# One conversion per weight tile group instead of two in a split-precision matrix pipeline, with tiles 0 and 1 of the second phase swapped

### Which function is being tuned?

```python
def spatial_gating_layer(x, norm_g, w_in, v_norm_g, w_s, b_s, w_out):
    h = rms_norm(x, norm_g)
    u, v, z = jnp.split(h @ w_in, 3, axis=-1)          # (512, 2048) @ (2048, 12288)
    u = jax.nn.gelu(u)
    v = rms_norm(jax.nn.gelu(v), v_norm_g)
    ...
    mixed = jnp.einsum('gts,bcsgd->bctgd', w_causal, v) + b_s.T[None, None, :, :, None]
    y = u * mixed * jax.nn.silu(z)
    return y @ w_out                                    # (512, 4096) @ (4096, 2048)

def forgetting_attention_layer(x, norm_g, w_in, f_bias, q_norm_g, k_norm_g, w_out):
    h = rms_norm(x, norm_g)
    proj = h @ w_in                                     # (512, 2048) @ (2048, 8208)
    q, k, v, z, f_logit = jnp.split(proj, [B_WIDTH, 2 * B_WIDTH, 3 * B_WIDTH, 4 * B_WIDTH], axis=-1)
    ...                                                 # normed q and k, causal softmax with forget gates
    y = out * jax.nn.silu(z)
    return y @ w_out
```

### What does the change do?

`high` and `low` each become one instruction for the whole group of three or four tiles, with one pair of semaphores (hi1_ready, lo1_ready); `high` of step g waits until all products of step g-2 are done, and the first product of a step waits until the whole group is there. Only the first step of a unit's first phase (not in units 0 and UB) keeps two instructions, tiles 0 to 1 and 2 to 3; there ScalarE signals the halves apart, and the products wait for both. In the second phase tiles 0 and 1 swap roles: the loads, the sum, and the products' tile indices. Where first_done was waited for at a unit's ends, m7_done and m4_done take its place, at the same product.

```diff
--- before.py
+++ after.py
@@ -231,13 +231,13 @@
         t2_stored = [sem("t2_stored0"), sem("t2_stored1")]
         hi1_ready = sem("hi1_ready")
         lo1_ready = sem("lo1_ready")
-        hi1_first = sem("hi1_first")
-        lo1_first = sem("lo1_first")
-        first_done = sem("first_done")
+        hi1_half = sem("hi1_half")
         step_done = sem("step_done")
         m1_done = sem("m1_done")
+        m7_done = sem("m7_done")
         m5_done = sem("m5_done")
         m6_done = sem("m6_done")
+        m4_done = sem("m4_done")
         m3_done = sem("m3_done")
         e1_ready = sem("e1_ready")
         e7_ready = sem("e7_ready")
@@ -369,13 +369,9 @@
 
             return u == 0 or u == UB
 
-        def first_tiles(a):
-
-            return a[:, 0:3:2, :]
-
-        def other_tiles(a, u, ph):
-
-            return a[:, 1:width_of(u, ph):2, :]
+        def halves_before(u):
+
+            return u - 1 if u <= UB else u - 2
 
         def width_of(u, ph):
             return 4 if first(u) == (ph == 1) else 3
@@ -532,7 +528,7 @@
                         sp.dma_start(slot[:, 0:4:3, :], k2).then_inc(loaded, 16)
                 else:
                     q = u * KP + k
-                    sp.dma_start(slot[:, 1:4:2, :], k2).then_inc(loaded, 16)
+                    sp.dma_start(slot[:, 0:4:3, :], k2).then_inc(loaded, 16)
                     sp.wait_ge(t2_stored[q % 2], (q // 2 + 1) * 16)
                     sp.dma_start(slot[:, 2, :], t2_dram[k, :, :]).then_inc(loaded, 16)
 
@@ -879,19 +875,19 @@
             act.activation(first_use[:, :], mhalf[:, 0:1], ACT.Copy)
 
             def high(u, ph, k):
-                g = step_of(u, ph, k)
-                hi, m = u_hi[:, u_of(g), :, :], raw_of(g)
+                g, n = step_of(u, ph, k), width_of(u, ph)
                 act.wait_ge(t_ready, g + 1)
                 if g == STEPS:
                     act.wait_ge(step_done, STEPS)
                 elif g == STEPS + 1:
                     act.wait_ge(tile_used, B0)
                 elif g >= 2:
-                    act.wait_ge(first_done, g - 1)
-                act.activation(first_tiles(hi), first_tiles(m), ACT.Copy).then_inc(hi1_first, 1)
-                if g >= 2 and not STEPS <= g < STEPS + 2:
                     act.wait_ge(step_done, g - 1)
-                act.activation(other_tiles(hi, u, ph), other_tiles(m, u, ph), ACT.Copy).then_inc(hi1_ready, 1)
+                if ph == 0 and k == 0 and not first(u):
+                    act.activation(u_hi[:, u_of(g), 0:2, :], raw_of(g)[:, 0:2, :], ACT.Copy).then_inc(hi1_half, 1)
+                    act.activation(u_hi[:, u_of(g), 2:4, :], raw_of(g)[:, 2:4, :], ACT.Copy).then_inc(hi1_ready, 1)
+                else:
+                    act.activation(u_hi[:, u_of(g), 0:n, :], raw_of(g)[:, 0:n, :], ACT.Copy).then_inc(hi1_ready, 1)
 
             def store_t2(u, k):
                 q = u * KP + k
@@ -974,7 +970,7 @@
                     act.wait_ge(own_stored, 16 * stores_before(u + 1))
                     act.wait_ge(cum_stored, 16)
                 act.activation(p1[:, :, :], pP, ACT.Copy).then_inc(e1_ready, 1)
-                act.wait_ge(first_done, step_of(u, 0, KP - 1) + 1)
+                act.wait_ge(m7_done, u + 1)
                 act.activation(p57[:, :, :], pX, ACT.Copy).then_inc(e7_ready, 1)
 
             def end_leave(u):
@@ -1431,7 +1427,7 @@
             def first_half(u, k):
 
                 g, one, end = step_of(u, 0, k), k == 0, k == KP - 1
-                pe.wait_ge(lo1_first, g + 1)
+                pe.wait_ge(lo1_ready, g + 1)
                 if u == 0:
                     pe.wait_ge(x1_ready, k + 1)
                 elif u == UB:
@@ -1448,10 +1444,11 @@
                     pe.wait_ge(z_ready, 2 * KP - 2)
                 elif one and u > 0:
                     pe.wait_ge(c21_ready, u)
-                product(pX, *x1(k, 0), g, 0, one, end).then_inc(first_done, 1)
+                mm = product(pX, *x1(k, 0), g, 0, one, end)
+                if end:
+                    mm.then_inc(m7_done, 1)
                 if one and u == 0:
                     turn(2)
-                pe.wait_ge(lo1_ready, g + 1)
                 if one and u > 0 and not first(u) and not first(u - 1):
                     wait_pR(u)
                     product(pR, *x1(k, a12), g, 3, one, end)
@@ -1492,13 +1489,14 @@
                     first_heads(3 * k + 1)
                 if one:
                     pe.wait_ge(e7_ready, u + 1)
-                product(pX, *x2(k, a22), g, 0, False, end, True).then_inc(first_done, 1)
+                mm = product(pX, *x2(k, a22), g, 1, False, end, True)
+                if end:
+                    mm.then_inc(m4_done, 1)
                 if last:
                     first_heads(3 * k + 2)
-                pe.wait_ge(lo1_ready, g + 1)
                 if one:
                     pe.wait_ge(e57_ready, u + 1)
-                mm = product(pY, *x2(k, t1), g, 1, False, end, True)
+                mm = product(pY, *x2(k, t1), g, 0, False, end, True)
                 if first(u):
                     if end:
                         mm.then_inc(m3_done, 1)
@@ -1848,7 +1846,7 @@
                 if ph == 0:
                     dve.tensor_tensor(m[:, 0:2, :], m[:, 0:2, :], m[:, 1:3, :], ALU.add).then_inc(t_ready, 1)
                 else:
-                    dve.tensor_tensor(m[:, 0, :], m[:, 3, :], m[:, 2, :], ALU.subtract if is_out(u) else ALU.add)\
+                    dve.tensor_tensor(m[:, 1, :], m[:, 3, :], m[:, 2, :], ALU.subtract if is_out(u) else ALU.add)\
                         .then_inc(t_ready, 1)
 
             def sum_t2(u, k):
@@ -1863,15 +1861,20 @@
                     dve.tensor_tensor(t2[:, q % 2, :], raw_of(g)[:, 0, :], raw_of(g)[:, 2, :], ALU.add)\
                         .then_inc(t2_ready, 1)
 
+            def low_halves(u):
+                g = step_of(u, 0, 0)
+                for i, (done, count) in enumerate(((hi1_half, halves_before(u) + 1), (hi1_ready, g + 1))):
+                    r = slice(2 * i, 2 * i + 2)
+                    dve.wait_ge(done, count)
+                    ins = dve.tensor_tensor(u_lo[:, u_of(g), r, :], raw_of(g)[:, r, :],
+                                            u_hi[:, u_of(g), r, :].bitcast(F32), ALU.subtract)
+                ins.then_inc(lo1_ready, 1)
+
             def low(u, ph, k):
-                g = step_of(u, ph, k)
-                hi, lo, m = u_hi[:, u_of(g), :, :].bitcast(F32), u_lo[:, u_of(g), :, :], raw_of(g)
-                dve.wait_ge(hi1_first, g + 1)
-                dve.tensor_tensor(first_tiles(lo), first_tiles(m), first_tiles(hi), ALU.subtract)\
-                    .then_inc(lo1_first, 1)
+                g, n = step_of(u, ph, k), width_of(u, ph)
                 dve.wait_ge(hi1_ready, g + 1)
-                dve.tensor_tensor(other_tiles(lo, u, ph), other_tiles(m, u, ph), other_tiles(hi, u, ph),
-                                  ALU.subtract).then_inc(lo1_ready, 1)
+                dve.tensor_tensor(u_lo[:, u_of(g), 0:n, :], raw_of(g)[:, 0:n, :],
+                                  u_hi[:, u_of(g), 0:n, :].bitcast(F32), ALU.subtract).then_inc(lo1_ready, 1)
 
             def x_sums1(k):
 
@@ -1959,7 +1962,7 @@
                     dve.wait_ge(v_stored, u * 128)
                 elif u <= NU:
                     dve.wait_ge(yA_stored[0], 16 * (u - VU))
-                dve.wait_ge(first_done, step_of(u, 1, KP - 1) + 1)
+                dve.wait_ge(m4_done, u + 1)
                 dve.tensor_tensor(cA[:, :, :], eU[:, :, :], pX, ALU.add).then_inc(c21_ready, 1)
                 dve.wait_ge(e57_ready, u + 1)
                 dve.scalar_tensor_tensor(e[:, :, :], e[:, :, :], -1.0, eU[:, :, :], ALU.mult, ALU.subtract)\
@@ -2069,7 +2072,7 @@
                     else:
                         sums(u, 1, 0)
                     if k == 0:
-                        low(u, 0, 0)
+                        low_halves(u)
                         sums_end(u - 1)
                         if u == 1:
                             sum_11(0)
```

### Where does the old version spend its time?

The page is one execution under the profiler, slowest core; times in us unless marked ns, Lnnn a source line. Parts: engine busy times, 40 slices in busy tenths (PEclk is TensorE's granted clock), DMA queues, the critical chain, the costliest instruction groups (busy, mean ns, idle before and its releaser), DMA issues.

```text
span 2250.5 us, 27146 instructions
## 1 busy us (share of the span) xinstructions
PE 2220.1 (99%) x10261; PEld 1832.9 (81%) x10261; DVE 1722.4 (77%) x2085; ACT 1153.8 (51%) x1651; POOL 214.2 (10%) x290
## 2 busy tenths in 40 slices
PE   8999999999999999999999999999999999999999
PEld 6888888888888888878788878888788888878887
DVE  8978878877877887888753388977977878677666
ACT  6756645554554554655442455454455455443432
POOL 0011001001211200001000000110110110120000
PEclk9999999999999999999999999999999999999999
DMA  8688777778988977888885455686687788764323
GB/s 288 231 269 270 257 249 254 255 242 270 280 270 265 276 246 225 283 277 275 252 226 164 129 174 185 207 267 208 203 284 222 215 292 263 233 229 141 99 85 122
DMA packets 252673, 516.45 MB, mean 229 GB/s; under 512 B 21488, under 2 KB 37408, under 8 KB 251520
## 3 DMA queue, kind: packets, MB, share of 16 engines
q1 hardware_dynamic: 198800, 383.31, 54.3%
q0 software_dynamic: 28304, 85.25, 12.1%
q10 hardware_dynamic: 25440, 46.17, 5.5%
HBM read 423.39 MB, written 103.97 MB: 234 GB/s over the span
## 4 chain that ended last, share of the span: by engine, by line
PE 89%; DVE 5%; DMA 4%; ACT 1%; issue 1%; SPq 0%; ACTq 0%; POOL 0%; DVEq 0%
PE ps L1407 22%; PE ps L1409 22%; PE ps L1408 22%; PE ps L1798 3%; PE ps L1800 3%; PE ps L1799 3%; PE ps L1584 2%; PE ps L1586 2%; PE ps L1585 2%; PE ps L1714 2%; PE ps L1658 2%; DMA raw<-in_b_w_in_dram 1%; PE ps L1538 1%; DVE u_lo L1870 1%; DVE raw L1849 1%
## 5 line engine op out<-in xcount | busy, mean ns | idle before, releaser
L891 ACT ACTIVATE u_hi<-raw 128x1024 fp32r<-128x1024 f32 x352 | 372.4, 1058 | 477.2 <-PE ps L1409 351.8
L1407 PE MATMUL ps<-u_hi,x1h 128*128 128x512 f32 x1408 | 552.2, 392 | 14.8 <-DVE u_lo L1870 10.3
L1408 PE MATMUL ps<-u_lo,x1h 128*128 128x512 f32 x1408 | 549.0, 390 | 0.0
L1409 PE MATMUL ps<-u_hi,x1l 128*128 128x512 f32 x1408 | 548.8, 390 | 0.0
L1870 DVE TENSOR_TENSOR u_lo<-raw,u_hi 128x1024 fp32r<-128x1024 f32 x352 | 429.3, 1220 | 148.6 <-ACT u_hi L891 148.5
L1407 PE MATMUL ps<-u_hi,x2h 128*128 128x512 f32 x1056 | 417.8, 396 | 0.9 <-ACT e L976 0.7
L1409 PE MATMUL ps<-u_hi,x2l 128*128 128x512 f32 x1056 | 411.6, 390 | 0.0
L1408 PE MATMUL ps<-u_lo,x2h 128*128 128x512 f32 x1056 | 411.1, 389 | 0.0
L894 ACT ACTIVATE u_hi<-raw 128x512 fp32r<-128x512 f32 (+1 forms) x352 | 297.3, 844 | 206.6 <-PE ps L1409 206.2
L1873 DVE TENSOR_TENSOR u_lo<-raw,u_hi 128x512 fp32r<-128x512 f32 (+1 forms) x352 | 334.7, 951 | 24.0 <-ACT u_hi L894 23.4
L1407 PEld LDWEIGHTS ps<-u_hi,x1h 128*128 128x128 f32 x1408 | 264.8, 188 | 76.3 <-DVE u_lo L1870 13.5
(11 more groups left out here) (249 smaller groups left out, 2471.1 us busy)
## 6 DMA issues: line engine op xcount, KB each, us to landing
raw<-in_a_w_in_dram SPq DMA_DIRECT2D x280, 512.0 KB, 4.7
raw<-in_b_w_in_dram SPq DMA_DIRECT2D x184, 512.0 KB, 4.7
t_rows<-t ACTq DMA_DIRECT2D x176, 256.0 KB, 4.9
raw<-t_rows SPq DMA_DIRECT2D x176, 256.0 KB, 4.7
raw<-in_a_w_out_dram SPq DMA_DIRECT2D x48, 512.0 KB, 5.4
w_raw<-in_a_w_out_dram SPq DMA_DIRECT2D x64, 256.0 KB, 3.5
w_raw<-in_b_w_out_dram SPq DMA_DIRECT2D x64, 256.0 KB, 2.7
vz<-vz_rows POOLq DMA_DIRECT2D x16, 512.0 KB, 5.4
```

The source lines that it names most:

```text
L891: act.activation(first_tiles(hi), first_tiles(m), ACT.Copy).then_inc(hi1_first, 1)
L1407: pe.matmul(dst[:, t, :], a, u_hi[:, s, pos, :], start=first, stop=False, skip_group_check=more)
L1408: pe.matmul(dst[:, t, :], a, u_lo[:, s, pos, :], start=False, stop=False, skip_group_check=more)
L1409: mm = pe.matmul(dst[:, t, :], b, u_hi[:, s, pos, :], start=False, stop=last, skip_group_check=more)
```

### How long did it take before?

| what | us |
|---|---|
| time, median of 3 (2251.53 to 2253.94) | 2252.74 |
| the profiled execution's own time | 2252.74 |
| its span in the trace | 2250.5 |
| TensorE busy (99% of the span) | 2220.1 |
| VectorE busy (77%) | 1722.4 |
| ScalarE busy (51%) | 1153.8 |
| VectorE waiting for raw tiles from DRAM in `sums` (L1849 on in_b_w_in), 18 times | 27.0 |
| granted TensorE clock | full in all 40 slices |

### What was predicted before the run?

The prediction took TensorE, busy 99% of the span, as the bound. It added 3 us for unit starts and 4 for late raw tiles: 2252.7 + 3 + 4, about 2259 us, range 2249 to 2273.

### What happened to the run time?

Change in run time: +1.2%.

The changed kernel takes 2279.22 us (median; 2278.45 to 2280.85) against 2253.34 us before in the same comparison. The ratio is 1.0117, 95% interval 1.0105 to 1.0129. The forecast was 2259 us (its terms add up to 2259.7), range 2249 to 2273: right in direction, but less than a quarter of the size. Over all 26 timed executions on record the changed kernel ran from 2274.8 to 2283.8 us, so single executions scatter by some 4 us around the middle.

A forecast was written before the change was run, and what follows sets the result against it.

The forecast's parts named there:

- fewer instructions can win back at most the 10.3 us of waiting for u_lo: ScalarE and VectorE: fewer instructions gain at most the 10.3 us that TensorE spends waiting for u_lo.
- in a three-tile step the slack shrinks from about 3 to 0.7 us: Three-tile steps: 3.25 us of rounding and subtraction, plus handoffs, fit into 4.09 us, leaving about 0.7 us of slack.
- a unit's start is tight: Unit starts, where VectorE is late from the sums: 0 to 0.4 us lost at each of some 21, about 3 us.
- late raw tiles: Where raw tiles come late from DRAM: chain to first product about 2 us longer, up to 12 us, 4 counted.
- strongest way to the other side: After unit ends: VectorE catches up, loads go out earlier, most of 10.3 us vanishes, about 2246 us; chance of faster 0.10.

### Why the prediction had the right sign and a quarter of the size

The main cause: a step's first product now waits for the whole group of three or four tiles, where it used to start on two. TensorE is busy 99% of the span before, so each time the whole group is ready later than the next start is due, the delay adds to the end; and the group is ready later still because rounding now starts only when the buffer's last product is done. With only the later first product put into the kernel before, and all instructions left in two parts, it took 2272.6 us against 2253.4. With only the rounding held back until the buffer's last product was done, it took 2256.3. With both waits and still no merged instruction it took 2279.8, as much as the changed kernel's 2279.2. And the changed kernel with the subtraction in two parts and the early first product put back (except in a unit's first step) took 2263.0.

A unit is a block of 1024 output columns. It has a first phase of eight steps with four tiles each and a second phase of eight steps with three (two units have it the other way about); u_hi and u_lo are the rounded tiles and what the rounding lost.

- **The prediction said that fewer instructions can win back at most the 10.3 us of waiting for u_lo: right.** ScalarE's busy time fell by 59.7 us and VectorE's by 16.3 us, and neither gained time. Both waits without the merged instructions gave the same time as with them.
- **It said that in a three-tile step the slack shrinks from about 3 to 0.7 us, and that this holds: right in all but a few places.** Of 20 second phases, 16 lost nothing that the step lengths show, and four lost 0.5 to 3.8 us, 6.4 in all. In the largest, ScalarE waited 4.65 us for a tile of y from DRAM (before: 3.87), and the three-tile groups behind it came late. TensorE waited 1.93 us there and then ran for a stretch at a granted clock of 0.50, which made up 1.7 of the 3.8 us.
- **It said that a unit's start is tight, the group whole at 745.7 against 745.9 wanted, so that 0 to 0.4 us are lost at each, about 3 us in all: this step failed.** The mechanism was right and the size was not: 15.6 of 29.0 us were lost there, 0.8 us on average over 20 starts, as the start times of matmuls show. Four things were mis-sized. First, there was no slack. The 745.9 was the moment at which ScalarE was released by the step's last product; TensorE starts the next step's first matmul before that, in the kernel before at 745.69, and the whole group was there only at 745.86 (743.51 plus the prediction's own 2.3 us for four tiles also makes 745.8, not 745.7). Second, a late handoff (u_lo becoming whole when TensorE already wants it) was counted at its lateness, and one just in time at nothing. A group 0.26 us late cost 0.42 us, as matmul starts went from 0.23 to 0.54 and 0.34 us apart (the recorded wait was 0.15 us), and a group that was whole 0.07 us ahead still cost 0.1 us. Third, the sum looked at a unit's third step only. Its first product, which now waits for two subtractions instead of one, lost 6.7 of the 15.6 us, most of it from 1500 us on. Fourth, it followed the chain through VectorE alone. In the eight units from about 490 us on that also gate, ScalarE first takes y out of PSUM and then rounds four tiles in 1.92 us, and VectorE idled 0.91 to 0.97 us for it in seven of them. With one VectorE instruction at the unit's start shortened by 1.1 us, VectorE idled 1.96 to 2.02 us there and the loss in the second and third steps stayed. In four units without that ScalarE work the same edit removed their 0.6 us, but three of them lost 0.4 to 0.8 us two or three steps later. The time of the changed kernel fell by 3 us with that edit, and so did that of the kernel before: VectorE's backlog alone does not set the loss.
- **It said that late raw tiles cost about 4 us more: not separated.** The recorded waits for u_lo went from 10.3 us in 6 to 25.8 us in 41, so the number grew more than their length (longest 2.8 and 2.7 us). VectorE's waits for these tiles fell from 27.0 to 21.1 us, which gives no sign that they came later. Steps four to eight of first phases lost 5.3 us; how much of that began with a late load was not measured alone.
- **Its strongest way to the other side, VectorE catching up so that loads go out earlier, 2246 us: did not happen.** VectorE waited longer for u_hi, not less: 277.1 us behind the merged rounding, where the two-part rounding had made it wait 148.5 + 23.4 us.

The two delays are not independent. In four units near the beginning, the later first product alone and the later rounding alone each lost 0.0 us, and both together 0.72 us a unit. Over the whole kernel the two alone give 19 + 3 us and together 26 us; the gap of some 4 us is close to the spread of single runs, while the per-unit figures are clear.

Some things stay open. The changed kernel with the shortened VectorE instruction ran from 2270.8 to 2281.4 us, and only its fastest execution was profiled, so where the slower ones lose was not seen. And each kernel's losses by place come from one profiled execution, in which one to three stretches at half the granted clock cost 1.6 to some 5 us (an estimate, from the steps that grew with the clock at 0.50); whether the executions that were only timed had as many is not known.

### What carries over to other kernels?

Before merging the instructions that feed the critical engine, ask at which tile it starts, and compare the time of the whole merged group with the start of its next matmul, not with the release that follows its last one. Look for the place where the feeding engines are furthest behind and follow the chain through each of them; average idle time (here VectorE 23%, ScalarE 49%) says nothing about it. On an engine that runs a dense stream, count a handoff that arrives just in time as a small loss (here 0.1 us when it was 0.07 us ahead, 0.4 us when it was 0.26 us late), and measure by start times, as busy time and the waits view both hide it. To learn what an engine's backlog is worth, shorten it in both kernels: here the same cut gave 3 us in each, and nothing of the difference.

### What did the hardware show that I had not expected?

TensorE loses time to a handoff before the profile shows a wait. In the changed kernel, a first matmul whose weight load had idled 0.25 us carried no wait itself, yet the next matmul came 0.33 us later instead of 0.23. With a recorded wait of 0.15 us the loss was 0.42 us. In all, the recorded waits for u_lo grew by 15.5 us while the span grew by 29.1. The Trainium skill (TensorE: Matmul & The Clock Gate, Step-by-step: what each phase is for) says that in a stream the next matmul is already queued while the last one drains, and that a single isolated matmul can't hide its drain. The trace fits that: the first matmul after a hold-up is recorded with about 0.50 us instead of 0.39, and the next start follows it after 0.33 to 0.34 us instead of 0.23.

A longer wait can cost more than itself. In the changed kernel TensorE waited 1.93 us for u_lo, took up work again at 1144.06, and from 1144.95 its starts were 0.43 us apart, with a granted clock of 0.50 (1.2 GHz) from 1146 to 1148 us; by 1148.5 they were 0.23 us apart again. That step was 1.7 us longer. Where only the rounding was held back, one such stretch, behind a wait of 2.29 us, is 1.6 of 3.2 us. Waits of 2.83 and 2.06 us in the kernel before and one of 2.06 us in the changed kernel (at 1094.18) were followed by no such stretch. The 40 slices of the profile's page show 90% or more throughout; start times, or the granted clock over windows of 2 us, show it.
